# GLU projections whose activations TensorE reads phase by phase

**Profiler page.** One profiled execution on the slowest core, in us unless ns is written; L12 is line 12 of the kernel. 1 busy time (PEld: TensorE's weight loads), 2 busy tenths in 40 slices (PEclk: granted clock), 3 DMA queues, 4 the chain that ended last, 5 costly groups with the idle time before them and its releaser, 6 DMA issues.

```text
span 1605.8 us, 22628 instructions; the slowest of 8 cores (1593.7 to 1605.8 us)
## 1 busy us (share of the span) xinstructions
PE 1337.1 (83%) x7500; PEld 714.2 (44%) x7500; DVE 1039.7 (65%) x1206; ACT 810.6 (50%) x1169; POOL 410.5 (26%) x810
## 2 busy tenths in 40 slices
PE   1689695656999799999789968754699999999996
PEld 1234353422444244444245545531256645666663
DVE  1580756766835799888486076676693449867675
ACT  3535454566115685554563455467601277654543
POOL 3171322210111264443013112010011115433320
PEclk8699887876999799999899979886799999999998
DMA  9957655862454165445645254263124334444443
GB/s 197 182 88 128 122 112 104 158 131 74 61 89 73 31 108 96 77 74 86 161 133 98 43 113 96 54 134 129 15 38 75 60 60 67 72 64 69 67 93 118
DMA packets 109264, 150.62 MB, mean 94 GB/s; under 512 B 40560, under 2 KB 56176, under 8 KB 108864
## 3 DMA queue, kind: packets, MB, share of 16 engines
q0 software_dynamic: 58304, 99.05, 39.0%
q1 hardware_dynamic: 50848, 50.14, 10.7%
HBM read 225.18 MB, written 22.94 MB: 155 GB/s over the span
## 4 chain that ended last, share of the span: by engine, by line
PE 59%; DVE 20%; ACT 8%; issue 7%; DMA 5%; POOL 1%; DVEq 0%; ACTq 0%; POOLq 0%; SPq 0%
PE psb L672 54%; PE psb L735 3%; DVE FT L1075 3%; DVE UC L1084 3%; DVE BR L1129 2%; DMA WB<-w_ada 2%; DVE GT L1056 1%; PE psb L701 1%; DVE X L1219 1%; DMA U<-u 1%; DMA XN<-xT 1%; DVE BI L1112 1%; DVE BI L1109 1%; DVE GT L1160 1%; DVE RX L1075 1%
## 5 line engine op out<-in xcount | busy, mean ns | idle before, releaser
L672 PE MATMUL psb<-H,WB 128*128 128x384 bf16 (+1 forms) x4000 | 773.8, 353 | 41.1 <-ACT H L826 27.6
L672 PEld LDWEIGHTS psb<-H,WB 128*128 128x128 bf16 x4000 | 395.0, 99 | 401.1 <-issue 75.1
L1201 DVE SCALAR_TENSOR_TENSOR FT<-UPB,PV,FT 128x896 f32<-128x896 bf16 (+2 forms) x288 | 274.5, 972 | 86.4 <-ACT FT L965 54.9
L963 ACT ACTIVATE UPB<-psb 128x128 bf16<-128x128 f32 (+5 forms) x175 | 118.2, 675 | 149.9 <-PE psb L672 149.2
L672 PE MATMUL psb<-GV,WB 128*128 128x384 bf16 (+1 forms) x960 | 184.6, 350 | 1.0 <-DVE GV L1208 1.0
L1084 DVE SCALAR_TENSOR_TENSOR UC<-FT,psb 128x128 bf16<-128x128 f32 (+5 forms) x28 | 79.1, 2988 | 149.9 <-PE psb L672 149.9
L965 ACT ACTIVATE FT<-psb,PV 128x128 f32<-128x128 f32 (+5 forms) x175 | 150.5, 860 | 18.3 <-DVE GV L1208 18.3
L735 PE MATMUL psb<-U,MX 128*128 128x192 bf16 (+1 forms) x640 | 68.8, 284 | 77.3 <-DVE MX L1100 50.2
L672 PEld LDWEIGHTS psb<-GV,WB 128*128 128x128 bf16 x960 | 94.3, 98 | 84.8 <-issue 4.2
L999 DVE SCALAR_TENSOR_TENSOR X<-psb,MOD,X 128x384 f32<-128x384 f32 (+4 forms) x113 | 90.5, 818 | 35.9 <-PE psb L672 35.8
L1237 POOL DMA_DIRECT2D WB<-w_in x104 | 55.8, 542 | 202.8 <-PE psb L672 175.7
(11 more groups left out here) (129 smaller groups left out, 1582.9 us busy)
## 6 DMA issues: line engine op xcount, KB each, us to landing
WB<-w_in POOLq DMA_DIRECT2D x104, 256.0 KB, 6.5
WB<-w_up POOLq DMA_DIRECT2D x96, 256.0 KB, 4.1
WB<-w_ada POOLq DMA_DIRECT2D x48, 256.0 KB, 11.7
WB<-w_dn POOLq DMA_DIRECT2D x48, 256.0 KB, 4.5
WB<-w_ro POOLq DMA_DIRECT2D x32, 160.0 KB, 4.0
XN<-xT SPq DMA_DIRECT2D x3, 1536.0 KB, 20.8
X<-xT SPq DMA_DIRECT2D x1, 4608.0 KB, 16.3
yT<-X SPq DMA_DIRECT2D x3, 1536.0 KB, 6.1
```

The lines of the kernel that those rows point to most:

```text
L672: mm = e.matmul(ps1(n, tl.cn), lhsT=wb(m)[:, k, :], rhs=rhs(x, tl), start=x == 0, stop=x == len(ks) - 1)
L963: e.activation(out=windows(UPB[:, s.sl, :], 2, c, 2), in_=c.ps, func=AF.Copy).then_inc(C.sems["act_up"], C.up("act_up", "UPB", p, i))
L1201: e.scalar_tensor_tensor(out=c.of(f), in0=windows(UPB[:, s.sl, :], 2, c, tap), scalar=pv("wfd", i * 3 + tap), in1=c.of(f), op0=ALU.mult, o ...
```

**Timings so far.**

| | before |
|---|---|
| measured time, median of 3 | 1609.17 us |
| profiled execution: its time, span of its slowest core | 1607.24 us, 1605.8 us |
| TensorE matmul busy | 1337.1 us (83%) |
| VectorE busy | 1039.7 us (65%) |
| ScalarE busy | 810.6 us (50%) |
| chain that ended last: TensorE, VectorE, ScalarE | 59%, 20%, 8% |
| mean granted TensorE clock, core 1 | 0.912 |

**Task.**

```python
h = _rmsnorm(x, p["g_norm1"]) * (1 + scale1) + shift1
z = h @ p["w_in"]
conf_v, conf_g, rnn_x, rnn_gate, mg_a, mg_b = jnp.split(z, IN_SPLITS, axis=-1)

u = conf_v * jax.nn.sigmoid(conf_g)                      # the GLU, 1024 channels
u, new_conf_buf = _causal_dwconv(conf_buf, u, p["w_conf_dw"], p["b_conf_dw"])   # width 31
u = jax.nn.silu(_layernorm(u, p["g_conf_ln"], p["b_conf_ln"]))
y_a = u @ p["w_conf_out"]
...
```

**Change tried.** The matmuls of the GLU projections take the same columns of `H` in another order: within a tile, first all columns of phase 0, then of phase 1, and so on. Gate and value then lie by phase in PSUM, and so does the tanh. The product reads and writes runs of one phase, with one instruction for each tile's prompt columns and one more for the samples; each waits for the matmuls of its own tile. Before, one instruction took all of a pass's prompt columns where its banks adjoin.

```diff
-    def phased(p, ch, c):
-        u = by_phase(UC[:, ch, 0:8 * NB[p]], NB[p])
-        if c.s:
-            return u[:, 116:196, :].rearrange("p (s w) q -> p s w q", w=5)[:, :, 4, :]
-        u = u[:, 4 + c.c0 // 8:4 + (c.c0 + c.cn) // 8, :]
-        return u.rearrange("p (b n) q -> p b n q", n=48) if p > 0 and c.cn > 384 else u
-
-    def in_blocks(p, c, a):
-        ...
+    def glu_pieces(p, ch, n0, f):
+        u = UC[:, ch, 0:8 * NB[p]].rearrange("p (q n) -> p q n", n=NB[p])
+        for tl in TILES[p]:
+            n = tl.cn // 8
+            np_ = tl.pn // 8
+            ft_ = f[:, tl.c0:tl.c0 + tl.cn].rearrange("p (q n) -> p q n", n=n)
+            ps = ps1(n0 + tl.t, tl.cn).rearrange("p (q n) -> p q n", n=n)
+            o = 4 + tl.c0 // 8
+            yield tl.t, u[:, :, o:o + np_], ft_[:, :, 0:np_], ps[:, :, 0:np_]
+            if tl.ns:
+                yield tl.t, u[:, :, 116:196].rearrange("p q (s w) -> p q s w", w=5)[:, :, :, 4], ft_[:, :, np_:n], ps[:, :, np_:n]
...
+        h_by_phase = lambda k, tl: tl.of(H, k).rearrange("p (n q) -> p q n", q=8)
...
-                proj(s, "pe_conf", "glu g", s.ps["g"], k8(s.w[0]), h_of, h_ready(p, 1))
-                proj(s, "pe_conf", "glu v", s.ps["v"], k8(s.w[1]), h_of, h_ready(p, 1))
+                proj(s, "pe_conf", "glu g", s.ps["g"], k8(s.w[0]), h_by_phase, h_ready(p, 1))
+                proj(s, "pe_conf", "glu v", s.ps["v"], k8(s.w[1]), h_by_phase, h_ready(p, 1))
...
-                for c in parts(p, s.ps["v"]):
-                    g.wait_ge(*C.at("glu v", p, i, c.t))
+                for t, u, th, val in glu_pieces(p, i, s.ps["v"], f):
+                    g.wait_ge(*C.at("glu v", p, i, t))
                     g.wait_ge(*C.at("glu tanh", p, i))
-                    e.scalar_tensor_tensor(out=phased(p, i, c), in0=in_blocks(p, c, c.of(f)), scalar=1.0, in1=in_blocks(p, c, c.ps), op0=ALU.add, op1=ALU.mult).then_inc(
+                    e.scalar_tensor_tensor(out=u, in0=th, scalar=1.0, in1=val, op0=ALU.add, op1=ALU.mult).then_inc(
                         C.sems["dve_conf"], C.up("dve_conf", "UC", p, i))
```

**Forecast.** The prediction took the mixing stage as a chain of waits through TensorE and VectorE in turn. A 76 us net read cost, about 10 us of it hidden, gave 1609 + 65 = 1674 us, between 1573 and 1692 us.

**After the run.** The kernel now needs 21.5% more time.

The changed kernel is slower by 21.5%: the ratio to the kernel before is 1.2149, with a 95% interval of 1.2118 to 1.2180. The undisturbed runs took 1954.5 and 1958.1 us, against about 1610 us; the median of all four, 1993.88 us, also holds two runs in which a die was held to a lower clock, and is left aside.

A forecast was written before the change was run, and what follows sets the result against it.

The forecast's parts named there:

- 65 us: Whole kernel: predicted net slowdown, 76 us over the 16 GLUs, of which about 10 us hide behind VectorE's own chains.
- the price of the change: GLU matmuls on TensorE: every column read lies 16 bytes from the last; 118 us for sixteen GLUs becomes twice that.
- I expect a scattered read to cost TensorE about half its rate: GLU matmuls reading H: half rate expected, though a scattered write costs VectorE about four times its contiguous time.
- the prediction's own sum: Sixteen GLUs: net +3.2 us for ten with the product on the chain, +7.4 us for six, 76 us together.
- its 30 us for the product: VectorE's product in the mixing stage: about 30 us gained after new waits if nothing else changes, giving 1579 us.
- 0.6 to 0.7 us for a piece: New VectorE product pieces: 0.6 to 0.7 us each, with each waiting for its own tile alone.
- TensorE idles through the product: Mixing stage: waits run through TensorE and VectorE in turn; the convolution starts only after the 4.68 us product and 1.33 us matrix.
- 3.8 us saved for a GLU of pass 0: Each GLU whose product lies on the chain, about 10 of 16: about 3.8 us saved in pass 0, 4.6 us in pass 1.

**Why the prediction had the right side and the wrong size.**

**The main cause.** The kernel is slower because TensorE reads columns that lie 16 bytes apart at a quarter of its pace: 32 matmuls of 512 columns take 28.80 us instead of 6.92 us, 48 of 384 columns 32.61 us instead of 7.81 us. Over 8 GLUs in each pass that is 8 x 21.9 + 8 x 24.8 = 374 us. With nothing but this read changed the kernel took 1970.59 us against about 1612 us, +358 us; with the new product alone and the read in order it took 1574.92 us, 37 us less than before.

**Right: the read decides, and it outweighs the product.** Slower by 346 us was measured (about 1956 against 1610 us), where the prediction said 65 us. The prediction saw that the price of the change is the spaced read on TensorE, and forecast a slower kernel at 0.60.

**Wrong: "I expect a scattered read to cost TensorE about half its rate".** This is the step that failed. The matmuls of the 16 GLUs, 118 us before, were put at twice that; measured they take 4.2 times as long. No matmul of the kernel before read so, and half was a guess. The nearest rows, a scattered write of VectorE of 4.68 us for 1,024 columns against 1.15 us for another operation between runs, had a ratio of four, and I set it aside. That four would have come out is in part luck: the same product without the scatter took 1.57 us, a ratio of 3.0, and no run ties the two engines' prices to each other. Half the pace is what eight bytes of spacing cost: with other spacings in the same matmuls 8 bytes gave 0.46 us for 512 columns and 16 bytes 0.91 us. With the measured 374 us for the read, the prediction's own sum, less its 30 us for the product, gives 344 us against a measured loss of 346 us; that this fits so well is luck as well, for the read by itself cost 358 us, and beside it the product gave back 12. The range, up to 1692 us, was too narrow for the same reason: its upper end was about a doubling, not the worst that a row showed.

**Two columns in 16 bytes were not enough.** With other spacings in the same matmuls, 32 bytes were hardly dearer than 16 (0.92 and 0.91 us), so the price stops growing once every column has 16 bytes to itself; two columns in 16 bytes ran at half pace (0.46 us, at a granted clock of 1.00), one, which is a spacing of 8 elements, at a quarter, and four were needed for the full pace. The Trainium skill, "SBUF — State Buffer", section "Door 1: The DMA port swizzle (why `[64,N]` ≈ `[32,N]`)", says that SBUF has lines of 16 bytes, that at least two uses of a line are needed for full bandwidth, and that bf16 can so be spaced by 8 elements for free. The traces fit it on the unit of 16 bytes and disagree on the rest for TensorE's reads; the measurement decides.

**Right in kind, off in size: the product.** The prediction gave 0.6 to 0.7 us for a piece and about 30 us for the kernel, if the read were free. A piece took 0.57 us on average, and the product alone gave 37 us. The way there was misjudged: it said that TensorE idles through the product, and counted 3.8 us saved for a GLU of pass 0. In the kernel before, TensorE works on a gate's matmuls meanwhile and waits 2.28 us, 2.95 us in pass 1. What made up for it is in part a wait that the prediction does not name, for PSUM banks that the product has to free: 11.9 us, now 2.0. With the wait for the mix matrix, 50.2 us and now 35.2, that is 25 of the 37 us; the rest is open.

**Not foreseen: with the slow read most of that gain is gone.** The ratio is 1.2224 with the slow read and the old product, 1.2149 with the slow read and the new one: 0.75% of about 1610 us, 12 us instead of 37. With the slow read and the old product the two waits were already down to 37.8 and 2.9 us; the new product took them to 32.0 us and none, 9 of the 12 us. One reason, by the rows and not by a test of its own: the 16 gate matmuls that follow a GLU start at half the granted clock, take 4.6 to 6.1 us instead of about 3.6, and so hide more of the 4.7 us product and the 1.3 us matrix. A saving on one engine is worth what the other engine would have waited, and here the other engine had become slow.

**The clock is not the cause.** The mean granted clock fell from 0.912 to 0.810, but the spaced matmuls start 0.90 us apart both at the full clock and at half of it. In pass 0 the clock fell to half under matmuls at a quarter of the pace and stayed full under those at half pace; that the slow read brings it down is likely, and no run tests it by itself. What the clock costs is 1 to 2.5 us behind a GLU, on matmuls that read in order.

**What to carry to other kernels.**

Before moving a rearrangement into a matmul's moving operand, count how many wanted columns lie in each 16 bytes: four bf16 columns kept the full pace here, two halved it, one quartered it. This transposing access was paid on one engine or the other, and TensorE with 118 us of such reads, times 4.2, was a dearer place than VectorE with 79 us of writes, which fell to about 26. The 37 us that the quick product gives alone are the price of the scatter, not a gain to be had: without the read by phase its values land in another order. When the price of an unseen access pattern decides the sign, take the upper end of the range from the worst ratio that any row of the trace shows for a similar pattern, as a bound and not as a price. And before counting an engine as idle through another's work, read its own timeline for that stretch.

**What was not expected of the hardware.**

- The spaced read has a pace in time, not in TensorE cycles: 0.90 us for 512 columns at a granted clock of 1.00 and of 0.50. Spacing beyond 16 bytes adds next to nothing (0.92 us at 32 bytes).
- The granted clock fell from 1.00 to 0.50 part of the way through 32 matmuls that followed each other without a gap in the records, with columns 16 bytes apart; through 32 matmuls at half pace, with pairs 16 bytes apart, it stayed at 1.00.
- VectorE pays for the same shuffle on its write side: 4.68 us for 1,024 columns written 392 bytes apart, against 1.57 us for the same columns in three pieces that read and write runs.
